# Clearing a stage's semaphores in SyncE's queue of the next stage instead of in a block between the two

**Profiler page.** How to read it: one execution, slowest core, us unless ns; L and a number is a source line. 1 busy time by engine, 2 the same in 40 slices (tenths; PEclk the granted TensorE clock), 3 DMA queues, 4 the chain that set the end, 5 groups by cost and what they waited for, 6 DMA issues and landing times.

```text
span 2686.5 us, 55254 instructions
## 1 busy us (share of the span) xinstructions
PE 2415.7 (90%) x19101; PEld 1351.9 (50%) x19102; DVE 1541.7 (57%) x1785; ACT 1338.1 (50%) x1395; POOL 824.0 (31%) x948
## 2 busy tenths in 40 slices
PE   6999978789989948999999999789998999999991
PEld 3544543667765524545455555345544555554550
DVE  2222226556654555891671667999679725155975
ACT  1111125256551225881671666888668715155861
POOL 1112212230002334342332443333434323233422
PEclk9999988999999968999999999999999999999996
DMA  8000016250004236992791878999989926167975
GB/s 317 18 18 18 9 58 213 64 148 0 0 20 155 94 118 224 355 398 70 265 354 30 289 274 291 399 398 393 344 292 396 352 66 219 31 225 265 355 280 201
DMA packets 180310, 538.46 MB, mean 200 GB/s; under 512 B 20736, under 2 KB 37554, under 8 KB 180206
## 3 DMA queue, kind: packets, MB, share of 16 engines
q1 hardware_dynamic: 150620, 487.79, 47.9%
q0 software_dynamic: 26720, 46.85, 7.7%
q10 hardware_dynamic: 2916, 3.14, 0.3%
HBM read 493.11 MB, written 45.20 MB: 200 GB/s over the span
## 4 chain that ended last, share of the span: by engine, by line
PE 47%; DVE 6%; issue 5%; ACT 2%; DMA 2%; ACTq 0%; DVEq 0%; POOL 0%; SPq 0%; POOLq 0%
PE psum L1975 42%; DVE arena L1880 5%; PE psum L1964 2%; PE psum L1959 2%; ACT arena L1799 1%; PE psum L1953 1%; DMA arena<-in_w_down 1%; DVE arena L1928 0%; DVE arena L1894 0%; DMA arena<-expert_inputs,arena 0%; DVE arena L1929 0%; DVE arena L1942 0%; DMA arena<-expert_lists 0%; ACT arena L1815 0%; DVE arena L1884 0%
## 5 line engine op out<-in xcount | busy, mean ns | idle before, releaser
L1975 PE MATMUL psum<-arena 128*64 128x512 bf16 x12528 | 1423.7, 383 | 69.3 <-DVE arena L1884 36.5
L1975 PEld LDWEIGHTS psum<-arena 128*64 128x64 bf16 x12528 | 718.6, 111 | 723.9 <-DVE arena L1880 49.4
L1880 DVE TENSOR_TENSOR arena<-arena 128x2048 bf16<-128x2048 f32 x384 | 862.4, 2287 | 187.6 <-ACT arena L1799 187.4
L1799 ACT ACTIVATE arena<-arena 128x2048 bf16<-128x2048 f32 x384 | 723.1, 1905 | 108.1 <-DVE arena L1880 60.0
L1735 POOL DMA_INDIRECT expert_sums<-arena x90 | 186.0, 2067 | 680.3 <-issue 659.8
L541 PE MATMUL psum<-arena 128*128 128x512 f32 (+2 forms) x864 | 303.1, 508 | 1.1 <-ACT arena L397 1.1
L541 PEld LDWEIGHTS psum<-arena 128*128 128x128 f32 x864 | 151.4, 192 | 131.0 <-issue 126.3
L1884 DVE TENSOR_TENSOR arena<-psum,arena 128x512 bf16<-128x512 f32 x87 | 59.9, 688 | 234.3 <-ACT arena L1809 234.3
L1715 POOL DMA_INDIRECT arena<-expert_inputs,arena x88 | 109.5, 1244 | 206.3 <-issue 130.3
L1805 ACT ACTIVATE arena<-psum 128x1024 bf16<-128x1024 bf16 x87 | 88.5, 1017 | 163.5 <-issue 153.7
L1820 ACT ACTIVATE arena<-psum,arena 128x512 f32<-128x512 f32 x87 | 59.2, 681 | 202.9 <-PE psum L1975 201.4
(11 more groups left out here) (254 smaller groups left out, 2171.8 us busy)
## 6 DMA issues: line engine op xcount, KB each, us to landing
arena<-in_w_gu SPq DMA_DIRECT2D x256, 1024.0 KB, 16.5
arena<-in_w_down SPq DMA_DIRECT2D x128, 1024.0 KB, 14.1
arena<-in_w_ada SPq DMA_DIRECT2D x12, 2048.0 KB, 9.9
arena<-in_x_sample SPq DMA_DIRECT2D x16, 512.0 KB, 3.4
arena<-in_w_in SPq DMA_DIRECT2D x3, 2048.0 KB, 19.9
expert_sums<-arena SPq DMA_DIRECT2D x10, 512.0 KB, 6.6
expert_inputs<-arena SPq DMA_DIRECT2D x10, 512.0 KB, 2.8
x_after_mixing<-arena SPq DMA_DIRECT2D x9, 512.0 KB, 2.6
```

Of the source, the lines that this page charges most:

```text
L1799: nc.scalar.activation(w_hi[p][c], raw[p][c], ACT.Copy).then_inc(sem(f"hi_made{c}"), 1)
L1880: nc.vector.tensor_tensor(w_lo[p][c], raw[p][c], w_hi[p][c], ALU.subtract).then_inc(sem(f"lo_made{c}"), 1)
L1975: last = nc.tensor.matmul(bank(b)[group(g)], parts[part][:, cols], w[:, kk, g * H:(g + 1) * H], start=False, stop=(k == KT - 1 and part == 1))
```

**Old kernel.**

| what | us |
|---|---|
| median of three executions | 2686.62 |
| the profiled execution, its own time | 2688.14 |
| its span, first to last instruction | 2686.5 |
| TensorE, matmuls busy | 2415.7 (90%) |
| VectorE busy | 1541.7 (57%) |
| ScalarE busy | 1338.1 (50%) |
| mean granted TensorE clock | 0.958 |

**Computes.**

```python
def trunk_layer(x, cond, w_ada, b_ada, norm_mix, mix_p, norm_ffn, ffn_p, rope, ctx_k, ctx_v, s0_f, s0_b):
    m = (jax.nn.silu(cond) @ w_ada + b_ada)[:, None, :]
    sh1, sc1, g1, sh2, sc2, g2 = jnp.split(m, 6, axis=-1)
    h = rms_norm(x, norm_mix) * (1 + sc1) + sh1
    mo, k_c, v_c, s_f, s_b = token_mixer(h, *mix_p, rope, ctx_k, ctx_v, s0_f, s0_b)
    x = x + g1 * mo
    h = rms_norm(x, norm_ffn) * (1 + sc2) + sh2
    x = x + g2 * moe_ffn(h, *ffn_p)
```

**Modification.** The block `clear` goes. When a stage ends, its semaphores that are not kept go into a list `past`. The next stage calls `clear_past(sp)` in SyncE's program, which clears them there; they are given back when that next stage has ended. Since they still count while the next stage runs, a name that is used again gets a new semaphore (the number of the stage is added to the name that the allocator sees). Stages 2, 3 and 4 have the call as the last thing in SyncE's queue, stage 5 has it ahead of the wait for `all_added`. What stage 5 leaves is cleared in a block of its own at the end of the program, as before.

```diff
-        sems = {}
+        sems, past, stages = {}, [], [0]
 
         def sem(name):
             if name not in sems:
-                sems[name] = nc.alloc_semaphore(name=name)
+                sems[name] = nc.alloc_semaphore(name=f"{name}_{stages[0]}")
             return sems[name]
+
+        def clear_past(eng):
+            for s_ in past:
+                eng.sem_clear(s_)
 
         @contextmanager
         def stage(keep):
@@
             held_on = "ident_in listed_out listed_in gathered added_up".split()
-            done = [n for n in sems if n not in keep.split() + held_on]
-            with nc.Block() as clear:
-                @clear.sync
-                def _(sp):
-                    for n in done:
-                        sp.sem_clear(sems[n])
-            for n in done:
-                nc.release_semaphore(sems.pop(n))
+            for s_ in past:
+                nc.release_semaphore(s_)
+            past[:] = [sems.pop(n) for n in list(sems) if n not in keep.split() + held_on]
+            stages[0] += 1
@@ stage 2
                 sp.wait_ge(sem("out_states"), 64)
+                clear_past(sp)
@@ behind stage 5
+        with nc.Block() as block:
+            @block.sync
+            def _(sp):
+                clear_past(sp)
+        for s_ in past:
+            nc.release_semaphore(s_)
```

**Estimate beforehand.** Bound at the places between stages, where all engines wait for SyncE's clears: 12.5 us of blocks plus 2.5 us of TensorE clock make 15.0 us, from the median of 2686.62 to 2671.6 us; range 2665 to 2678.

**After the run.** The kernel now needs 0.57% less time.

The changed kernel took 2671.57 us (median of six executions, 2669.22 to 2675.50), the kernel before 2686.76 on the same chip. The ratio is 0.9943 with a 95% interval of 0.9930 to 0.9955, so between 12.1 and 18.8 us came off. Forecast were 2671.6. How much of the 15.0 us in that sum was right is another matter, and the traces tell it.

What follows compares the result with a forecast made beforehand.

Steps and rivals of the forecast that it cites:

- The clears lie on the path of all engines: Between stages 1 to 5, nothing hides SyncE's clears; removing the four second blocks saves 12.5 us.
- SyncE's waiting covers them: In stages 2 to 5, SyncE's idle time hides the 182 moved clears, at least six times over; cost nothing.
- The third place gives 2.5 us by its clock: Between stages 3 and 4, TensorE's clock stays up after 2.0 us idle; gain 2.5 us, ends 0 and 2.8.
- rival A: Between stages 3 and 4 the clock falls as well; only the clears' 12.5 us come off, 2674.1 us; chance 0.30.
- The first place gives nothing: Between stages 1 and 2, TensorE's clock still falls, gain taken as 0; at best ScalarE begins about 1 us sooner.
- The second place gives nothing: Between stages 2 and 3, TensorE's clock still falls, gain taken as 0; up to 2.6 us if it stayed up.
- B: Moved clears delay SyncE's loads or meetings: 2674 us if one place is uncovered, 2686.6 if all; chance 0.04.
- C: Shifted code makes the loops of 32 experts fetch instructions, 48 us more, 2720 us; chance 0.03.
- D: Between stages, something the long gap hid, a drain or DMA, fills it: 2680 to 2686 us; chance 0.08.
- The last block: At the program's end, the same 100 semaphores are cleared uncovered; its 6.2 us stay as before, nothing won.

Runs made afterwards that it cites:

- e1: Changed kernel with the second block put back, empty, at all five ends of stages: 2673.49 us, ratio 0.9950 to the kernel before.
- e7: Kernel before, its blocks of clears kept in place, but neighbouring semaphore numbers cleared by one range instruction: 2670.95 us, ratio 0.9940.
- e3: Changed kernel with every clear of stages 2 to 5 made twice, 364 instead of 182: 2672.49 us, ratio 0.9941; run again, 2672.80 us, 0.9945.
- e5: Changed kernel with the clears first in SyncE's queue of stages 2 to 5, ahead of all loads: 2673.90 us, ratio 0.9945.
- e8: Changed kernel with the old block of 65 clears kept between stages 1 and 2 alone: median 2676.56 us, ratio 0.9961 to the kernel before.
- e2: Changed kernel with the block of 38 clears kept between stages 3 and 4 alone: 2673.01 us, ratio 0.9959 to the kernel before.
- e6: Changed kernel with neighbouring semaphore numbers cleared by one range instruction, in the stages and the last block: 2667.90 us, ratio 0.9924 to the kernel before.

**Why the prediction was right, and where it was not.**

**The number.** Forecast 2671.6, measured 2671.57. That the range holds it follows from the one large term, the clears. That it fits to 0.1 us is luck: the clock terms of the first and the third place were wrong, in opposite directions, and the comparisons themselves scatter by 4 us.

**The clears lie on the path of all engines: right.** The four gaps, 12.5 us from the earlier trace rows and 12.6 with one digit more, went as a whole. This one term is 12.6 of the 16.6 us that the traces give in the end, and e1 and e7 show what it consisted of: 0.33 us for each meeting (forecast some 0.3) and the rest at 55 to 71 ns for each instruction.

**SyncE's waiting covers them: right.** The clears end 12.0 us before the meeting in the tightest stage. The cover there was as forecast (17.9 us from the first clear to the meeting, 17.8 in the sum), but the 38 clears used 5.9 us of it instead of 2.7, as some of them took up to 681 ns. The doubling in e3 shows that twice as many would still be free. Why those few were slow stays open; at the front of the same queue (e5) none of the 38 took over 29 ns.

**The third place gives 2.5 us by its clock: wrong.** The forecast was that the clock would stay up with an idle time of 2.0 us, which is the 4.31 us ahead of 801.23 less the 2.3 us of the second block; behind the 4.31 us it had read 0.54 from 801.1 to 807.7. The idle time came out at 1.99, and the clock fell all the same, only for half as long:

```profile
785.19 0.63 PE L1523 MATMUL psum<-arena 128*128 128x128 f32 x4 [1.99 <-POOL arena L1388]
...
786.60 1.09 PE L1523 MATMUL psum<-arena 128*128 128x128 f32 x4 [0.78 <-POOL arena L1388]
```

The first group runs at the full clock (0.60 was its time there), the second at half. The clock was down for 3.4 us, from 786.5 to 789.9, against 6.8 us before, from 800.3 to 807.1 (most of the stretch of the earlier trace rows that reads 0.54). Stage 4 shrank by 1.1 us on the mean, not 2.5. The step that failed was the inference from a gap of 2.66 us without a fall to one of 2.0. The length of the gap alone does not decide. At the place with 2.66 us the clock stayed up in twelve of the fourteen traces, and in two it fell, in the second trace of the kernel before like this (the first had 0.66 us for these four matmuls and a clock of 1.00):

```profile
326.19 1.12 PE L593 MATMUL psum<-arena 128*128 128x128 f32 x4 [2.67 <-DVE arena L516]
...
325.80:329.00 3.20, 2.81 (x7) 1.78 (x8) 1.03 (x3) 0.00 (x0) 0.00 (x0) 0.50 0.00 0
```

At the third place it fell in seven of the eight traces with 1.99 us. What the prediction had against itself stood in rival A, the thin work of TensorE between the gaps of 2.0 and 0.78 us, while behind the 2.66 us long matmuls follow at once. That this is the reason fits, but no run tests it alone. In one trace of e3 the clock did not fall at the third place at all, and stage 4 took 185.7 us, 2.7 under the kernel before. That is the size that was forecast, for a case that came once in eight traces.

**The first place gives nothing: wrong.** I took 0 because an idle time of 3.1 us (7.61 less the 4.5 of the second block) would still bring a fall. It does, but later, after the eight matmuls that stage 2 starts with, and in most traces for a shorter time. Stage 2 lost 2.9 us (six traces against three). The range had 1.0 for this, for ScalarE's earlier start, and that part came out at 0.9; the longer stretch of full clock behind it was not in the prediction at all. So of the clock's terms one was 1.4 us too large and one 2.9 us too small, and they cancelled in part: the traces give 12.6 + 2.9 + 1.1 = 16.6 us on the mean. With the trace of 137.2 us counted in it is 1.8 instead of 2.9, and 15.5 in all. The timed comparisons gave 15.3, 15.6 and 11.8. For the scatter of the clock's falls the sum has no term, and it was not small: stage 2 moved by 0.8 us in either kernel and once by 7.

**The second place gives nothing: not refuted.** The idle time came out at 3.95 us and the clock fell there in every trace of the changed kernel, as forecast. What stage 3 gained or lost by it is hidden in its scatter.

**The rivals.** B (the clears turn up again) is excluded by the clears' ends in the traces and by e3. C (instruction fetch) did not happen: the page has 29 packets in that queue as before, and stage 5 took 1689 to 1691 us in place of 1689. D is excluded by the first instructions of each stage, 0.1 to 0.2 us behind the meeting. A was right that the clock would fall at the third place, and wrong that nothing would come of the shorter gap. The last block stayed at 6.1 us as forecast, and it is where I missed a cheap gain: I took the number of clears as given.

What stays open: that the gap before stage 2 costs 2.9 us rests on traces, three against six, with 137.2 and, with the clears in front, 134.8 among the short gaps; the timed runs of e8 and e2 are too coarse to confirm it. Nor does any run show what makes the clock stay down longer in those two.

**What to carry to other kernels.**

The housekeeping block between two stages stood on every engine's path here, 2.3 to 4.5 us at each place, however idle SyncE was that did the work. Ask first how many instructions such a block needs and then where they stand: here 4 range clears in place of 65 gave as much as moving all of them, and both together gave the most. Read each stage's length in more than one trace before a difference of a few us gets an explanation; here stage 1 ranged over 8 us in fourteen traces with its work unchanged, stages 3 and 5 moved by 2 to 3.4 us in the same kernel, and stage 2 once by 7. And one gap after which TensorE's clock stayed up does not say that it stays up behind every shorter one: behind 2.66 us it stayed at 1.00 in twelve of fourteen traces, behind 1.99 us it fell in seven of eight.

**What the runs showed of the hardware.**

One clear of one semaphore costs SyncE 55 to 71 ns from start to start, on the mean of a series; only the 38 near the end of stage 4 took longer, 0.16 us each on the mean and some 0.7 us for a few. A clear that takes a range costs little more: 61 to 87 ns from start to start in e6 and e7, where 9 of them cleared a hundred semaphores in 0.6 us from the first to the last. Leaving an empty block right behind another meeting cost 0.33 us in e1, the same within 0.01 in five places. TensorE's granted clock has two levels in all fourteen traces, 0.50 and 1.00 of full speed, and is at the lower one for 29 to 48 us of a stage 2 of 129 to 137 us, in executions of nearly the same program; the extremes go together (29 us with 129.0, 48 us with 137.2), those between do not line up. Behind the same idle time of 2.7 us in the same code the clock fell in two of fourteen traces.
